# A hybrid decoder layer on eight cores: new step times for the DeltaNet, HGRN and attention stages, and the HGRN weights loaded in two halves

### What does this kernel compute?

```
xn = rmsnorm(x, g_pre_mix)
hg_q, hg_f, hg_i, hg_gate, gdn_qkv, gdn_z, gdn_a, gdn_b, mem_q, gates = split(xn @ w_in)
o_hg, s_hg    = hgrn2(hg_q, 1 - f, hg_i, log f, s_hg)          # 4 heads, 128x128 state
qkv, conv_new = silu(causal_conv(gdn_qkv, conv_buf, w_conv))   # width 4
o_gdn, s_gdn  = gdn(l2norm(q), l2norm(k), v, beta, glog, s_gdn)
   # per chunk: X = (I + M)^-1 [v*b, k*b*exp(G)]; v_new = u - w S; o = q exp(G) S + Aqk v_new
   # S = exp(GC) S + (k exp(GC - G))^T v_new,  Aqk = tril(q k^T) * exp(G_t - G_s)
o_mem  = softmax(mem_q @ mem_k^T / sqrt(128)) @ mem_v          # 256 memory tokens, 4 heads
merged = sum_b sigmoid(gates_b) * (o_b @ w_br_b)
h = x + rmsnorm(merged @ w_out, g_post_mix)
y = h + rmsnorm((silu(gate) * up) @ w_ffn_out, g_post_ffn)
```

### Which lines change?

All times of the steps in both tables are set anew, some lags too; the window of the samples (`GLAST`, j = 8) has an offset of its own for each stream; and `st_l` is replaced by a stream W with two steps, of which the first loads `whg` rows 0 to 3 once TensorE's last conv (`cv`, 8, 5) is done, and the second rows 4 to 7 under the conditions of before.

```diff
--- before.py
+++ after.py
@@ -263,18 +263,18 @@
 
 TIMES = {
     "period": 28.0,
-    "A": (0.0, 2.0, 6.0, 8.0, 10.0, 12.0, 14.0, 17.5, 21.0, 24.5),
-    "B": (1.0, 4.0, 10.2, 10.5, 12.5, 14.5),
-    "M": (0.0, 2.5, 5.0, 6.4, 8.9, 11.4),
+    "A": (0.0, 2.2, 5.9, 7.9, 9.9, 11.9, 13.9, 17.4, 23.2, 24.4),
+    "B": (1.0, 4.0, 10.2, 10.3, 12.5, 14.5),
+    "M": (0.0, 2.5, 4.6, 6.8, 8.9, 11.4),
     "M_at": 4.5,
     "M_pitch": 14.6,
-    "A8": (0.0, 1.2, 3.2, 5.2, 7.2, 9.2, 11.2, 13.2, 15.2, 18.2),
-    "A8_at": -29.4,
-    "K": (-0.2, 3.4, 8.4, 12.4, 16.4),
-    "K_at": -27.0,
-    "a": (-0.6, 5.5),
-    "a_at": -5.4,
-    "q": (-5.4,),
+    "A8": (-10.5, -8.5, -6.3, -2.7, -2.6, 0.0, 0.9, 1.5, 2.6, 4.9),
+    "A8_at": -33.8,
+    "K": (-6.0, -0.9, 6.5, 7.0, 12.1),
+    "K_at": -25.6,
+    "a": (-0.4, 19.4),
+    "a_at": -3.6,
+    "q": (-7.2,),
     "q_at": -3.0,
     "G": (0.0, 2.7),
     "G_at": 2.2,
@@ -283,51 +283,59 @@
     "H_at": 68.0,
     "H_pitch": 6.5,
     "k": (0.0, 3.1),
-    "k_at": 124.6,
+    "k_at": 125.6,
     "k_pitch": 5.5,
-    "v": (2.5,),
+    "v": (3.0,),
     "v_at": 186.4,
-    "v_pitch": 3.9,
+    "v_pitch": 4.0,
     "g": (-3.4,),
-    "g_at": 3.6,
-    "ge": (-0.4, 1.6, 5.0, 6.9),
+    "g_at": 2.5,
+    "ge": (-2.2, -1.1, 5.7, 11.9),
     "ge_at": 53.7,
     "h": (0.1,),
     "h_at": 67.0,
     "he": (0.0, 2.5, 3.5, 5.0),
-    "he_at": 122.0,
-    "m": (0.4, 4.8, 6.4, 12.4),
-    "m_at": 176.0,
+    "he_at": 121.7,
+    "m": (-1.9, 2.5, 4.1, 9.0),
+    "m_at": 174.1,
     "ve": (-0.8,),
-    "ve_at": 220.0,
+    "ve_at": 223.6,
 }
 LAGS = {
     "pe": {},
     "act": {'B': {1: 1.9, 2: 1.4, 4: 0.1, 0: 0.6, 5: 0.1}, 'M': {4: 0.5}, 'k': {1: 1.7}, 'G': {0: 0.2}},
     "dve": {'A': {3: 0.9}},
-    "pool": {'B': {3: 0.7}, 'k': {1: 2.6}},
+    "pool": {'B': {3: 0.7}, 'k': {1: 2.6}, 'A': {4: 3.2}},
 }
 GTIMES = {
     "period": 66.0,
-    "L": (0.0, 5.9, 11.3, 15.7, 19.9, 31.2, 32.5, 36.9, 42.5, 47.2, 53.0, 57.2, 67.5),
-    "R": (67.3, 73.2, 79.1, 91.5, 98.0, 116.7, 123.5, 132.1),
-    "G": (-63.0, -57.0, -50.3),
-    "A": (-74.0, -66.4, -64.4, -62.1, -54.8, -50.6, -50.5, -50.0, -46.7, -35.9, -30.7, -26.5, -21.0),
-    "P": (-20.9, -15.4, -10.8, 0.6),
+    "L": (0.0, 5.9, 11.8, 15.8, 19.9, 31.2, 32.5, 36.9, 42.5, 47.2, 54.9, 57.2, 67.1),
+    "R": (67.5, 72.1, 79.8, 92.1, 98.6, 117.3, 123.1, 130.9),
+    "G": (-63.0, -57.6, -50.2),
+    "A": (-72.7, -66.4, -64.4, -62.1, -54.8, -50.8, -50.7, -50.0, -46.7, -35.9, -30.6, -26.8, -21.2),
+    "P": (-19.8, -15.4, -10.8, 0.6),
     "B": (-91.6, -81.4),
-    "E": (-80.0, -69.2),
+    "E": (-81.7, -74.7),
+    "W": (495.1, 508.4),
+    "sample_L": 1.1,
+    "sample_R": 1.1,
+    "sample_G": 0.5,
+    "sample_A": -0.2,
+    "sample_P": 0.2,
+    "sample_B": -0.2,
+    "sample_E": -8.6,
     "N": (-5.5, -0.5, 2.9, 6.2, 7.9),
     "N_at": -117.3,
     "N_pitch": 10.4,
     "N2_at": -65.2,
     "N2_pitch": 9.1,
-    "C": (-118.0, -103.1, -74.4, -41.1),
+    "C": (-118.0, -102.2, -76.8, -41.0),
 }
 GLAGS = {
-    "pe": {'L': {2: 1.2}, 'R': {0: 0.8}, 'G': {1: 1.8}},
-    "act": {'A': {6: 2.1, 9: 1.4, 12: 1.5, 1: 0.1, 10: 0.9}, 'P': {1: 6.1, 3: 1.1, 2: 1.8, 0: 3.7}, 'G': {2: 1.8, 1: 1.1}, 'R': {5: 0.6, 0: 0.5, 4: 2.9, 7: 3.4}, 'B': {0: 1.0}},
-    "dve": {'P': {2: 3.1, 3: 0.1, 1: 1.3, 0: 0.6}, 'A': {1: 0.6, 2: 2.6, 8: 0.4}, 'L': {12: 0.8}, 'R': {5: 0.8, 2: 1.0, 3: 2.7, 4: 0.2}, 'G': {2: 0.1}, 'B': {0: 1.9}},
-    "pool": {'B': {0: 2.6, 1: 0.5}, 'A': {9: 2.1, 2: 1.0, 11: 1.1}, 'P': {1: 2.2, 3: 3.4}, 'R': {5: 2.6, 3: 3.3, 4: 1.0}, 'G': {2: 1.4, 1: 3.6}},
+    "pe": {'L': {2: 1.2}, 'R': {0: 0.8, 1: 0.6}, 'G': {1: 1.8}},
+    "act": {'A': {6: 2.1, 9: 1.4, 12: 1.5, 1: 0.1, 10: 0.9}, 'P': {1: 6.1, 2: 1.8, 0: 3.7}, 'G': {2: 1.8, 1: 1.1}, 'R': {5: 0.6, 0: 0.5, 4: 2.9, 7: 3.4}, 'B': {0: 1.0}},
+    "dve": {'P': {2: 3.1, 3: 0.1, 0: 0.6}, 'A': {2: 2.6, 8: 0.4}, 'L': {12: 0.8}, 'R': {5: 0.8, 2: 1.0, 3: 2.7, 4: 0.2}, 'G': {2: 0.1}, 'B': {0: 1.9}},
+    "pool": {'B': {0: 2.6, 1: 0.5}, 'A': {9: 2.1, 2: 1.0, 11: 1.1}, 'P': {1: 2.2, 3: 3.4}, 'R': {5: 2.6, 3: 3.3, 4: 1.0, 6: 3.4}, 'G': {2: 1.4, 1: 3.6}},
 }
 
 
@@ -702,7 +710,10 @@
         for stream in "LRGAPBE":
             for j in range(len(GW)):
                 for s, t in enumerate(GTIMES[stream]):
-                    steps.append((GTIMES["period"] * j + t, len(steps), (stream, j, s)))
+                    at = GTIMES["period"] * j + t + (GTIMES["sample_" + stream] if j == GLAST else 0.0)
+                    steps.append((at, len(steps), (stream, j, s)))
+        for s, t in enumerate(GTIMES["W"]):
+            steps.append((t, len(steps), ("W", 0, s)))
         for ti in range(NX.ntiles):
             for s, t in enumerate(GTIMES["N"]):
                 at = GTIMES["N_at"] + GTIMES["N_pitch"] * ti if ti < 2 else GTIMES["N2_at"] + GTIMES["N2_pitch"] * (ti - 2)
@@ -1539,15 +1550,18 @@
                 e.tt(N[0:TT, c, :, 0:TT], N[0:TT, c, :, 0:TT], idb, ALU.add).then_inc(*g_pool.up("NTI", j, c))
             yield
 
-        def st_l(j):
-            if GW[j][4]:
-                e.wait_ge(g_pe, "qs", 8, 1, 1)
-                e.wait_ge(g_dve, "kn", 8)
-                for k in range(8):
-                    e.dma(whg[:, k, :], w_hg[:, k, :]).then_inc(*wb_ld[k].up("hgrn"))
-            yield
-
-        gdn_all(e, "pool", {"L": st_l, "R": st_r, "G": st_g, "A": st_a, "P": st_p, "E": st_e})
+        def st_w(_):
+            e.wait_ge(g_pe, "cv", 8, 5)
+            for k in range(4):
+                e.dma(whg[:, k, :], w_hg[:, k, :]).then_inc(*wb_ld[k].up("hgrn"))
+            yield
+            e.wait_ge(g_pe, "qs", 8, 1, 1)
+            e.wait_ge(g_dve, "kn", 8)
+            for k in range(4, 8):
+                e.dma(whg[:, k, :], w_hg[:, k, :]).then_inc(*wb_ld[k].up("hgrn"))
+            yield
+
+        gdn_all(e, "pool", {"W": st_w, "R": st_r, "G": st_g, "A": st_a, "P": st_p, "E": st_e})
 
 
     def sp_gdn(e):
```

### Where does the old version spend its time?

One profiled execution on the slowest core, in us unless ns is written; L12 is line 12 of the kernel. 1 busy time (PEld: TensorE's weight loads), 2 busy tenths in 40 slices (PEclk: granted clock), 3 DMA queues, 4 the chain that ended last, 5 costly groups with the idle time before them and its releaser, 6 DMA issues.

```text
span 1634.6 us, 29672 instructions; the slowest of 8 cores (1614.0 to 1634.6 us)
## 1 busy us (share of the span) xinstructions
PE 1426.9 (87%) x12327; PEld 879.4 (54%) x12438; DVE 786.4 (48%) x1248; ACT 695.3 (43%) x1344; POOL 548.1 (34%) x582
## 2 busy tenths in 40 slices
PE   3678888887569888888699999999999999999996
PEld 2467767666447667666444444445444444444542
DVE  4676666556427778565622222248532332323421
ACT  2786666566535556666522222256212112112221
POOL 4434555544424233212133333357322112112102
PEclk9789999898779878998699999999999999999998
DMA  8426656541776343423651111033751432423311
GB/s 178 111 85 80 102 87 88 76 67 28 134 145 166 93 117 117 78 40 66 109 111 32 27 27 27 14 114 112 245 194 72 149 114 100 150 98 109 137 52 46
DMA packets 44886, 159.21 MB, mean 97 GB/s; under 512 B 6444, under 2 KB 7696, under 8 KB 43664
## 3 DMA queue, kind: packets, MB, share of 16 engines
q0 software_dynamic: 31296, 110.49, 32.2%
q1 hardware_dynamic: 13456, 46.82, 8.3%
HBM read 191.34 MB, written 36.36 MB: 139 GB/s over the span
## 4 chain that ended last, share of the span: by engine, by line
PE 71%; DVE 10%; ACT 9%; DMA 4%; issue 3%; POOL 2%; POOLq 0%; DVEq 0%; ACTq 0%; SPq 0%
PE psum L106 69%; PE psum L111 2%; ACT L116 2%; ACT glnv L116 1%; DMA wkv<-w_mem_kv 1%; DMA wfi<-w_ffn_in_h 1%; DVE hS L121 1%; ACT mP L116 1%; DVE hth L158 1%; ACT hln L116 1%; ACT gth L116 1%; DVE xs L127 1%; DVE gGT L158 1%; DMA new_gdn_p<-gS 0%; DMA decay_h<-gGT 0%
## 5 line engine op out<-in xcount | busy, mean ns | idle before, releaser
L106 PE MATMUL psum<-hnT,wfi 128*128 128x512 bf16 (+1 forms) x1727 | 313.6, 341 | 5.0 <-DMA wfi<-w_ffn_in_h 3.4
L106 PEld LDWEIGHTS psum<-hnT,wfi 128*128 128x128 bf16 x1760 | 147.8, 98 | 169.2 <-DMA wfi<-w_ffn_in_h 4.2
L106 PE MATMUL psum<-xnT,wgate 128*128 128x512 bf16 (+1 forms) x937 | 190.2, 345 | 1.2
L116 ACT ACTIVATE fth<-psum 128x512 f32<-128x512 f32 x110 | 57.5, 523 | 235.3 <-PE psum L106 229.2
L116 ACT ACTIVATE mgth<-psum 128x512 f32<-128x512 f32 (+1 forms) x120 | 62.0, 522 | 197.7 <-DVE mgterm L133 116.5
L133 DVE SCALAR_TENSOR_TENSOR fs<-fth,psum 128x512 f32<-128x512 f32 x110 | 65.4, 594 | 143.4 <-ACT fth L116 142.6
L106 PEld LDWEIGHTS psum<-xnT,wgate 128*128 128x128 bf16 x960 | 83.2, 99 | 93.3 <-issue 3.6
L106 PE MATMUL psum<-wfoa,actT 128*128 128x512 bf16 (+1 forms) x566 | 129.7, 379 | 0.6
L101 POOL DMA_DIRECT2D wfi<-w_ffn_in_h x88 | 47.1, 536 | 234.4 <-PE psum L106 230.4
L106 PE MATMUL psum<-xnT,whg 128*128 128x256 bf16 (+1 forms) x864 | 101.3, 277 | 0.0
L133 DVE SCALAR_TENSOR_TENSOR mgterm<-mgth,psum 128x512 f32<-128x512 f32 (+1 forms) x80 | 47.5, 594 | 110.8 <-PE psum L106 94.4
(11 more groups left out here) (333 smaller groups left out, 2762.6 us busy)
## 6 DMA issues: line engine op xcount, KB each, us to landing
wfi<-w_ffn_in_h POOLq DMA_DIRECT2D x88, 512.0 KB, 3.6
w_ffn_in_h<-w_ffn_in POOLq DMA_DIRECT2D x22, 512.0 KB, 15.2
xt<-x_prompt SPq DMA_DIRECT2D x16, 512.0 KB, 4.5
oxt<-x_prompt SPq DMA_DIRECT2D x16, 512.0 KB, 3.9
y_prompt<-fyt SPq DMA_DIRECT2D x16, 512.0 KB, 2.6
wgate<-w_in_gates POOLq DMA_DIRECT2D x8, 768.0 KB, 7.1
w_ffn_out_h<-w_ffn_out POOLq DMA_DIRECT2D x22, 256.0 KB, 16.2
wfoa<-w_ffn_out_h POOLq DMA_DIRECT2D x17, 256.0 KB, 3.8
```

What stands on the lines that cost most here:

```text
L106: return self.go(self.h.matmul(out, lhsT=lhsT, rhs=rhs, start=start, stop=stop))
L116: return self.go(self.h.activation(out=out, in_=in_, func=func, **kw))
```

### What were the times without the change?

| | |
|---|---|
| median of 3 runs | 1636.61 us (1635.6 to 1637.88) |
| the profiled execution | 1636.47 us |
| its span on core 0, the slowest | 1634.6 us (the other cores 1614.0 to 1631.1) |
| busy on core 0 | PE 1426.9 us (87%), DVE 786.4 (48%), ACT 695.3 (43%), POOL 548.1 (34%) |
| DMA | 159.21 MB, mean 97 GB/s |

### What did the forecast say?

It took core 0, the slowest, as the bound, with TensorE waits in the DeltaNet windows, hand-over and HGRN/attention. -2.3 - 0.5 - 1.1 - 1.5 = -5.4 us from 1636.47 gave 1631.1 us; range 1623.5 to 1640, the forecast's own 1628.5 to 1634.

### Faster or slower?

Run time went down by 0.69%.

The changed kernel takes 1625.72 us in the median of 4 runs (1622.31 to 1627.25), beside 1636.27 us for the kernel before: a ratio of 0.9931, 95% interval 0.9912 to 0.9951, or 10.5 us less in the medians (by the ratio 11, interval 8 to 14). The forecast was 5.4 us less.

What follows compares the result with a forecast made beforehand.

Steps and rivals of the forecast that it cites:

- third rival: HGRN and attention, 483 to 812 us: half of TensorE's mP wait goes, -7.7 us, 1624.9 us; chance 0.20.
- Step 1: DeltaNet windows, POOL: decay load ahead of gcext's preparation delays ACT's first copy; +1.1 us at the start, later windows 0.
- the rival of the blocked copy: DeltaNet windows: the decay load blocks ACT's copy in every window, +7.2 us in all, 1643.7 us; chance 0.14.
- Step 2: DeltaNet windows 3 to 7: VectorE makes gAqkT earlier, ending TensorE's wait for it; -1.5 us.
- Step 3: DeltaNet windows: TensorE's last chunk-1 solve products go ahead of the state block; 0, bounds -1 and +1.
- Steps 4 and 5: Last prompt window's u and w products earlier, -0.6 us; hand-over: state store lands earlier, -1.3, and wkv loads, -0.5.
- the term of 1.3: Gate at the DeltaNet stage's end: earlier whg loads let the state's store land sooner, opening it 1.3 us earlier.
- The 0.5 at wkv: Hand-over: wkv loads, with no whg in front of them, land 0.5 us earlier beyond the gate's gain.
- first rival: Hand-over: gate stays at 442.8 or wkv lands at 467.2 anyway, so nothing before 467 counts; 1634.4 us, chance 0.26.
- The DeltaNet order and the halves of whg: DeltaNet stage and hand-over: -2.3 us at the gate and -0.5 us more at the wkv loads' landing.
- The 96 pieces: Behind the gate: TensorE does all sample f, g, q pieces before memory K and V, 32 into idle time; -1.1 us.
- Step 6: HGRN and attention, 483 to 812 us: some twenty swaps save a tenth of TensorE's mP wait, -1.5 us.

Runs made afterwards that it cites:

- e4: Changed kernel with the load of the decay rows put back behind gcext's preparation on POOL; 1625.1 us, ratio 0.9932 to the kernel before.
- e2: Changed kernel with the HGRN and attention numbers of before, leaving the DeltaNet order and whg halves alone; 1635.4 us, ratio 1.0000 to the kernel before.
- e6: Kernel before with new numbers for the sample's HGRN projection, memory K and V and first attention projection alone; 1630.7 us, ratio 0.9973.
- e1: Kernel before with the changed kernel's numbers for the HGRN and attention stage alone; 1626.8 us, ratio 0.9944.
- e12: Kernel before with one gate piece hth ahead of state copy hSbf on ACT in seven of eight windows; 1635.4 us, ratio 1.0014.

### Why was the prediction right, and where it was not?

The sign and the range held; the size was half of what came, and the parts were wrong in their shares. 1625.72 us lies outside the forecast's own range of 1628.5 to 1634 and beside the third rival's 1624.9, and by the prediction's own sign for that rival, 812 us reached more than 8 us earlier, it was the third: the median core is at that mark 8.4 us earlier. So the range held because it took in most of that rival, not because the forecast's working was right there, and the early steps, which gave the time less than they were put at, made up for a part of what the last one gave it more.

- **Step 1** (+1.1 us): right in its mechanism. The copy was 8.2 us late and its idle time took most of it. On core 0 0.8 us is left at the Exp; the median core is 0.6 us later at window 1, and e4 gives that back. In the windows the idle time of 0.99 us was there as said, so in the time the rival of the blocked copy did not come true, though ACT does wait for POOL now. The write is one of 4 KB (4x256, f32), not of 1 KB. The rule of the Trainium skill (DMA: Bandwidth & Descriptors, Anatomy of one DMA), some 2.0 us for a small transfer, is near the windows' 2.23 us from 215.03 to 217.26 (1.6 us from the write's issue to its landing), and not the start's 7.7 us, where the sum had gone by the row.
- **Step 2** (-1.5 us): right in its mechanism, and its size cannot be read. No wait for gAqkT is left ahead of TensorE's matmuls in 130 to 440 us on core 0. The shortest step from one window to the next is 40.0 to 40.3 us in the five kernels with the new order, 40.9 in the nine others. But from window 1 to window 7 the medians have 263.0 us both before and after, as TensorE's stops (last section) scatter by more than this.
- **Step 3** (0) was not looked at by itself.
- **Steps 4 and 5** (-0.6, -1.3, -0.5): the store landed as early as said and more (2.1 us), the gate is held by gzsgS as said, and yet the term of 1.3 was wrong: it was read on core 0, the slowest, and was there on three cores only. The 0.5 at wkv did not come in this pair: from its issue to its first matmul it is 21.5 us before and 23.1 after, in the median. Over all kernels' cores it is 22.5 in the mean with the old DeltaNet order and 21.7 with the new, so that half of the first rival stays open.
- **The slowest core.** The DeltaNet order and the halves of whg were given 2.8 us. The mean core has 3.8 (e2), the slowest 0.6, in an interval of some 2.5 us to either side of zero. The step that failed here is an unspoken one, that what a core gains the time gains.
- **The 96 pieces** (-1.1 us): too small. e6 has 2.7 us in the stretch, 4.4 us in the time (interval 1.3 to 7.5), but it gives K, a and q new places too, so that the pieces bring this is not shown.
- **Step 6** (-1.5 us) is the step that failed. It measured -8.4 us for the windows' streams, +2.1 for the cache and sample streams, and in time -9.2 for all of the stage's numbers (e1). The third rival, 7.7 us, was near, and had 0.20. The prediction read TensorE's waits there, found them many and small, and took a tenth of the largest row. What it did not read was ACT's queue: what ready work stands behind an instruction that waits. One such swap, of mP and hv, measured 3.7 us by itself. The row itself fell less than the rival said, from 15.4 us to 11.1 in the changed kernel on core 0:

```profile
PE psum L111 <- ACT mP L116: 11.1, 10, 3.7
```

That rival's number was thus nearer than its mechanism.

### What carries over to other kernels?

Where TensorE's waits are small and many and name one engine, read that engine's own waits, and for each of them what is queued behind it and was ready: one swap of a ready piece ahead of a waiting one took 2.1 us from TensorE's wait and 3.7 us from its block here. A long wait is no reason by itself: 5.7 us less of the largest one on ACT gave nothing (e12), as the piece put ahead of it was not ready and waited 5.4 us more in its turn. And where the time is the slowest of several cores, read a term on all of them before it is counted.

### What was not expected of the hardware?

In the DeltaNet stage TensorE stands still at places that differ from core to core and run to run, for up to 5.7 us at once in these two kernels, with nothing that the profile names to wait for. On core 0 of the kernel before:

```profile
339.27 0.41 PE L106 MATMUL psum<-gVb,gPT 64*64 64x64 bf16 x14 [4.33 <-issue]
```

From 130 to 430 us such time sums to 15.5 us on core 0 and to 2.2 us on core 2 of the same execution (total, times, longest):

```profile
PE psum L106 <- issue: 15.5, 10, 4.3
```

```profile
PE psum L106 <- issue: 2.2, 2, 1.8
```

Core 2 takes 40.9 to 41.1 us for each of four windows in a row, core 0 up to 48.0. The mean over the cores is 10.3 us before and 11.9 after, so the change did not remove it. Over the 112 cores of all fourteen traces this sum goes along with how far a core's span lies from the mean of its execution (correlation 0.84, 1.2 us of span for each us of it), so it accounts for most of the distance between the slowest core and the mean, as far as a correlation can say.

The Trainium skill (Runtime: NRT & Kernel Launch, Instruction fetch mechanics) says that instructions are fetched in blocks of 256 and that this is mostly hidden. The traces agree, and they show that the long stops are such fetches. The DMA queues of core 0 in the stop above, 334.9 to 339.3 us, have one packet of 16 KB in a queue of its own (packets, MB, share):

```profile
q8 instruction: 1, 0.02, 1.7%
```

It runs from 336.64 to 337.81 us, and TensorE goes on at 339.27. From 130 to 430 us the fourteen traces have 268 such stops of over 2 us. Each has a 16 KB packet of this queue in it, which ends 0.6 to 1.6 us before TensorE goes on; of stretches of the same lengths put at random 45 in 100 have one. And counted from the start in TensorE's recorded weight loads and matmuls, each of the 268 stops comes 183 to 188 behind a multiple of 256. Some 3500 such block ends lie in that time, so about one in thirteen shows a long stop, and none does from 485 to 790 us. Why a fetch comes late at one block and not at another stays open.
